# First step of two triangular inverses: masked in the triangle's own layout, transposed once

### What does this kernel compute?

```python
a = jnp.where(strict, jnp.einsum("bhncd,bhnsd->bhncs", k_beta, k) * decay, 0.0)
t_inv = lax.linalg.triangular_solve(eye + a, jnp.broadcast_to(eye, a.shape),
                                    left_side=True, lower=True)
u = jnp.einsum("bhncs,bhnse->bhnce", t_inv, v_beta)
w = jnp.einsum("bhncs,bhnsd->bhncd", t_inv, k_beta * jnp.exp(g)[..., None])

# the second recurrence, step by step in the reference
sa = jnp.einsum('bhvk,bhk->bhv', state, a_t)
state = state * w_t[:, :, None, :] + sa[..., None] * b_t[:, :, None, :] + v_t[..., None] * k_t[:, :, None, :]
```

### What does the change do?

The first step reads A untransposed. VectorE multiplies the even columns of each 64x64 triangle by a subdiagonal mask (the odd columns of the identity) into X, and subtracts X from the identity's even columns in a new tile T0, which is the transpose of the first U. TensorE transposes T0 once, ScalarE copies the result from PSUM into U, and level 1 uses T0 where it used the transposed copy of U. The identity is written into T0 instead of U by GpSimd; T0 shares memory with gm in the delta core, so the next spread into gm waits for the first level's product. In the delta core the masking of block B+1 is placed at step 11 of block B on VectorE. In the recurrence, the masking is placed ahead of the weights split of VectorE that follows the copies of A, and the first gram G1 is placed ahead of the transposes on TensorE. FIRST goes from 2 to 3 and one entry of FILL from 2 to 1. A gap of 48 floats a partition is put ahead of the arena.

```diff
+        sb("arena_gap", [P, 48])
         arena_at = nc.sbuf_base
...
             def start_pe(self, pe, r, h):
-                A = self.A(r)
-                for i, j, f, rows, _ in self.tiles(h):
-                    bank, o = self.turned_bank(h, i)
-                    mm = nc.tensor.matmul(bank[rows, o:o + 64], A[rows, j, rows], ident[rows, rows], start=True, stop=True)
-                mm.then_inc(self.x_psum, 1)
+                p, T0 = self.parts[h], self.T0(r)
+                pe.wait_ge(self.first_t, 4 * self.nth(r, 0, h, 1))
+                for i in range(0, len(p), 2):
+                    pair = T0[:, p[i] // 2].rearrange("p f c -> p (f c)")
+                    if self.halves:
+                        for q in range(2):
+                            rows = slice(64 * q, 64 * q + 64)
+                            mm = nc.tensor.transpose(self.bt[h][q][:, 32 * i:32 * i + 64], pair[rows], ident[rows, rows])
+                    else:
+                        bank, o = self.turned_bank(h, i)
+                        mm = nc.tensor.transpose(bank[:, o:o + 128], pair, ident[:, :])
+                mm.then_inc(self.first_psum, 1)
...
             def x_pe(self, pe, r, l, h):
-                pe.wait_ge(self.u_ready, 2 * self.nth(r, l - 1, h, self.levels))
-                self.turn_pe(U, h).then_inc(self.t_psum, 1)
+                if l == 1:
+                    pe.wait_ge(self.first_u, 2 * self.nth(r, 0, h, 1))
+                else:
+                    pe.wait_ge(self.u_ready, 2 * self.nth(r, l - 2, h, self.levels - 1))
+                    self.turn_pe(U, h).then_inc(self.t_psum, 1)
...
             def start_dve(self, dve, r, h):
+                x = self.X.rearrange("p f j c -> p (f j) c")
+                for f in range(2):
+                    rows = slice(64 * f, 64 * f + 64)
+                    nc.vector.tensor_tensor(x[rows, 0:n, :], A[rows, p[0]:p[0] + n, 64 * f:64 * f + 64:2],
+                                            eye[rows, 1:64:2].unsqueeze(1).broadcast_to([64, n, 32]), ALU.mult).then_inc(self.first_x, 1)
+                dve.wait_ge(self.identity, r + 1)
+                dve.wait_ge(self.first_x, 2 * self.nth(r, 0, h, 1))
+                for f in range(2):
+                    rows = slice(64 * f, 64 * f + 64)
+                    for q in range(2):
+                        turned = slice(64 * q, 64 * q + 64)
+                        nc.vector.tensor_tensor(T0[turned, p[0] // 2:p[0] // 2 + n // 2, f, 0:64:2],
+                                                eye[rows, 0:64:2].unsqueeze(1).broadcast_to([64, n // 2, 32]), x[rows, q:n:2, :],
+                                                ALU.subtract).then_inc(self.first_t, 1)
+
+            def start_act(self, act, r, h):
+                act.wait_ge(self.first_psum, self.nth(r, 0, h, 1))
...
+                    nc.scalar.activation(u, bank.rearrange("p (j c) -> p j c", c=64), ACT.Copy).then_inc(self.first_u, 1)
...
-            FILL = ((1, 2, 1, 1, 1, 1, 1, 1, 1, 2, 1, 1, 1),) + 2 * ((2, 1, 1, 1, 1, 1, 1, 1, 1, 1, 1, 2, 1),) + (
+            FILL = ((1, 1, 1, 1, 1, 1, 1, 1, 1, 2, 1, 1, 1),) + 2 * ((2, 1, 1, 1, 1, 1, 1, 1, 1, 1, 1, 2, 1),) + (
...
-            FIRST = 2
+            FIRST = 3
...
                 elif i == 11:
                     self.last_x_dve(dve, B)
-                else:
+                    if B + 1 < self.NB:
+                        dve.wait_ge(self.g_A_ready, 8 * B + 16)
+                        self.inv.start_dve(dve, B + 1, 0)
...
             def spread_pool(self, pool, B):
                 if B:
-                    pool.wait_ge(self.g_D_psum, 2 * B - 1)
+                    pool.wait_ge(self.inv.u_psum, self.inv.nth(B - 1, 0, 0, self.inv.levels - 1))
...
+            def first_pool(self, pool, B):
+                pool.wait_ge(self.g_D_psum, 2 * B + 1)
+                self.inv.pool(pool, B)
...
                         pe.wait_ge(AC.sem, AC.at["A", 0, 1])
                         pe.wait_ge(DV.sem, DV.at["A", 1, 1])
+                        self.gram_pe(self.ka, self.al, acc[1], i).then_inc(PE.sem, PE.one(("G1", i)))
                         self.inv.start_pe(pe, 0, 0)
```

More of the change, by code:

```diff
@@ L1158, in build, with __init__ @@
         class Inverse:
-            def __init__(self, tag, parts, levels, A, U, T, X, bt, bx, halves=False):
+            def __init__(self, tag, parts, levels, A, U, T0, T, X, bt, bx, halves=False):
                 self.parts, self.levels, self.A, self.U, self.T, self.X, self.bt, self.bx, self.halves = parts, levels, A, U, T, X, bt, bx, halves
+                self.T0 = T0
+                self.first_x = sem(tag + "_first_x")
+                self.first_t = sem(tag + "_first_t")
+                self.first_psum = sem(tag + "_first_psum")
+                self.first_u = sem(tag + "_first_u")
                 self.identity = sem(tag + "_identity")
@@ L1181, in all_done @@
             def all_done(self, r):
-                return 2 * len(self.parts) * self.levels * (r + 1)
+                return 2 * len(self.parts) * (self.levels - 1) * (r + 1)
             def second(self, m, l):
@@ L1194, in pool @@
             def pool(self, pool, r):
-                U = self.U(r)
-                nc.gpsimd.tensor_copy(U[:, :, :], eye[:, :].unsqueeze(1).broadcast_to([P, U.shape[1], 64])).then_inc(self.identity, 1)
+                T0 = self.T0(r).rearrange("p j f c -> p (j f) c")
+                nc.gpsimd.tensor_copy(T0, eye[:, :].unsqueeze(1).broadcast_to([P, T0.shape[1], 64])).then_inc(self.identity, 1)
             def turned_bank(self, h, i):
@@ L1231, in u_pe @@
             def u_pe(self, pe, r, l, h):
-                pe.wait_ge(self.x_ready, 2 * self.nth(r, l, h, self.levels))
-                pe.wait_ge(self.t_ready, self.nth(r, l - 1, h, self.levels - 1))
+                T = self.T0(r) if l == 1 else self.T
+                pe.wait_ge(self.x_ready, 2 * self.nth(r, l - 1, h, self.levels - 1))
+                if l > 1:
+                    pe.wait_ge(self.t_ready, self.nth(r, l - 2, h, self.levels - 2))
                 for i, j, f, rows, turned in self.tiles(h):
-                    mm = nc.tensor.matmul(self.bx[h][i % 2][rows, 256 + i // 2 * 32:256 + (i // 2 + 1) * 32], self.T[turned, j // 2, f, :],
+                    mm = nc.tensor.matmul(self.bx[h][i % 2][rows, 256 + i // 2 * 32:256 + (i // 2 + 1) * 32], T[turned, j // 2, f, :],
                                           self.X[turned, f, j // 2, :], start=True, stop=True)
@@ L1240, in t_act @@
                 p = self.parts[h]
-                act.wait_ge(self.t_psum, self.nth(r, l - 1, h, self.levels - 1))
+                act.wait_ge(self.t_psum, self.nth(r, l - 2, h, self.levels - 2))
                 for f in range(2 if self.halves else 0):
@@ L1253, in x_dve @@
                 mask = lvmask[:, l, :].unsqueeze(1).broadcast_to([P, n, 32])
-                dve.wait_ge(self.x_psum, self.nth(r, l, h, self.levels))
+                dve.wait_ge(self.x_psum, self.nth(r, l - 1, h, self.levels - 1))
                 for f in range(2):
@@ L1268, in start_dve @@
             def start_dve(self, dve, r, h):
-                p = self.parts[h]
-                n = len(p) // 2
-                dve.wait_ge(self.x_psum, self.nth(r, 0, h, self.levels))
-                for q in range(2):
[L1274 to L1284, removed]
+                p, A, T0 = self.parts[h], self.A(r), self.T0(r)
+                n = len(p)
+                x = self.X.rearrange("p f j c -> p (f j) c")
@@ new lines, in start_act @@
+            def start_act(self, act, r, h):
+                p, U = self.parts[h], self.U(r)
+                n = len(p)
+                act.wait_ge(self.first_psum, self.nth(r, 0, h, 1))
+                for q in range(2):
+                    if self.halves:
+                        u, bank = U[:, p[0] + q:p[0] + n:2, :], self.bt[h][q][:, 0:32 * n]
+                    else:
+                        u, bank = U[:, p[0] + q * n // 2:p[0] + (q + 1) * n // 2, :], self.bt[h][0][:, q * 32 * n:(q + 1) * 32 * n]
+                    nc.scalar.activation(u, bank.rearrange("p (j c) -> p j c", c=64), ACT.Copy).then_inc(self.first_u, 1)
@@ L1428, in __init__ @@
                 self.g_zhh = sem("gdn_zhh")
-                self.inv = Inverse("gdn_inv", (range(8),), 6, lambda r: self.A[r % 2], lambda r: self.Uc[r % 2], self.T, self.X,
+                self.inv = Inverse("gdn_inv", (range(8),), 6, lambda r: self.A[r % 2], lambda r: self.Uc[r % 2],
+                                   lambda r: self.gm[:, 0:4, :].rearrange("p j (f c) -> p j f c", f=2), self.T, self.X,
                                    ((aux[0],),), ((aux[1], banks[3]),))
@@ L1838, in dve @@
                 self.grams_dve(dve, 0)
-                self.inverse_dve(dve, 0, 0)
+                dve.wait_ge(self.g_A_ready, 8)
+                self.inv.start_dve(dve, 0, 0)
                 self.norms_dve(dve, 7)
@@ L1844, in dve @@
                     for i, n in enumerate(self.FILL[B]):
```

(43 more changed lines are left out.)

### What did one profiled run look like?

How to read it: one execution, slowest core, us unless ns; L and a number is a source line. 1 busy time by engine, 2 the same in 40 slices (tenths; PEclk the granted TensorE clock), 3 DMA queues, 4 the chain that set the end, 5 groups by cost and what they waited for, 6 DMA issues and landing times.

```text
span 1600.5 us, 27808 instructions
## 1 busy us (share of the span) xinstructions
PE 1585.1 (99%) x11143; PEld 1346.4 (84%) x11143; DVE 1046.7 (65%) x1600; ACT 906.8 (57%) x1383; POOL 266.6 (17%) x233
## 2 busy tenths in 40 slices
PE   9999999999999999999999999999999999999999
PEld 8888888888888888887877788888887787789987
DVE  6665566765556665597666566655657855769973
ACT  6665465655446664596555456554557632566652
POOL 2221001122101220024031001220040200004320
PEclk9999999999999999999999999999999999999999
DMA  8666565566656666553322348666553313456652
GB/s 279 202 190 190 186 198 183 185 192 190 197 171 211 188 194 195 178 162 101 94 81 84 103 146 223 193 189 196 152 168 117 94 31 93 158 176 188 189 185 92
DMA packets 209250, 261.90 MB, mean 164 GB/s; under 512 B 21803, under 2 KB 145122, under 8 KB 209122
## 3 DMA queue, kind: packets, MB, share of 16 engines
q1 hardware_dynamic: 208834, 259.60, 52.3%
q10 hardware_dynamic: 288, 0.52, 0.1%
HBM read 259.01 MB, written 1.05 MB: 162 GB/s over the span
## 4 chain that ended last, share of the span: by engine, by line
PE 91%; DVE 4%; ACT 3%; issue 1%; DMA 0%; POOL 0%; SPq 0%; DVEq 0%; ACTq 0%
PE acc L499 14%; PE acc L501 13%; PE acc L500 13%; PE acc L532 9%; PE acc L538 6%; PE aux L532 5%; PE tr L532 5%; PE tr L538 3%; PE aux L538 3%; PE acc L534 1%; PE aux L499 1%; PE acc L535 1%; PE aux L501 1%; PE aux L500 1%; ACT high L462 1%
## 5 line engine op out<-in xcount | busy, mean ns | idle before, releaser
L472 DVE TENSOR_TENSOR low<-raw,high 128x1024 fp32r<-128x1024 f32 (+1 forms) x488 | 593.0, 1226 | 344.2 <-ACT high L462 343.2
L462 ACT ACTIVATE high<-raw 128x1024 fp32r<-128x1024 f32 (+1 forms) x488 | 508.2, 1049 | 333.3 <-PE acc L501 174.5
L532 PE MATMUL acc<-xhl,high 128*128 128x512 f32 x640 | 199.1, 392 | 0.0
L499 PE MATMUL acc<-high,xhl 128*128 128x512 f32 (+2 forms) x464 | 190.0, 410 | 0.8 <-ACT prod L1772 0.3
L499 PE MATMUL acc<-high,hh 128*128 128x512 f32 x472 | 184.9, 392 | 0.0
L501 PE MATMUL acc<-high,hl 128*128 128x512 f32 x472 | 183.8, 389 | 0.0
L500 PE MATMUL acc<-low,hh 128*128 128x512 f32 x472 | 183.7, 389 | 0.0
L501 PE MATMUL acc<-high,xhl 128*128 128x512 f32 (+2 forms) x464 | 178.6, 385 | 0.0
L500 PE MATMUL acc<-low,xhl 128*128 128x512 f32 (+2 forms) x464 | 177.8, 383 | 0.0
L538 PEld LDWEIGHTS acc<-xhl,low 128*128 128x128 f32 x800 | 144.6, 188 | 26.6
L538 PE MATMUL acc<-xhl,low 128*128 128x256 f32 x800 | 158.1, 279 | 0.0
(11 more groups left out here) (526 smaller groups left out, 2727.2 us busy)
## 6 DMA issues: line engine op xcount, KB each, us to landing
raw<-in_ffn_w_gate_up SPq DMA_DIRECT2D x350, 256.0 KB, 3.3
raw<-in_ffn_w_down SPq DMA_DIRECT2D x176, 256.0 KB, 3.0
raw<-in_gdn_w_in SPq DMA_DIRECT2D x96, 256.0 KB, 3.0
raw<-in_ffn_up SPq DMA_DIRECT2D x88, 256.0 KB, 3.2
raw<-in_w_in SPq DMA_DIRECT2D x72, 256.0 KB, 2.9
raw<-in_sc_w_in SPq DMA_DIRECT2D x48, 256.0 KB, 3.1
raw<-in_ffn_down SPq DMA_DIRECT2D x44, 256.0 KB, 2.9
raw<-in_gdn_w_out SPq DMA_DIRECT2D x32, 256.0 KB, 2.9
```

What stands on the lines that cost most here:

```text
L462: nc.scalar.activation(high[t % HIGHS][:, 0:n], raw[t % RAWS][:, 0:n], ACT.Copy).then_inc(high_ready, 1)
L472: nc.vector.tensor_tensor(low[t % RAWS][:, 0:n], raw[t % RAWS][:, 0:n], high[t % HIGHS][:, 0:n].bitcast(F32), ALU.subtract).then_inc(low_r ...
L499: nc.tensor.matmul(o, a, wh, start=(k0 + kk == 0), stop=False)
L532: nc.tensor.matmul(o, high[t % HIGHS][:, cols], far[:, k0 + kk, :, :].rearrange("p two t -> p (two t)"), start=(k0 + kk == 0), stop=False)
```

### What were the times without the change?

| what | value |
|---|---|
| median of 3 runs | 1601.43 us (1601.16 to 1601.45) |
| profiled execution, own time | 1602.28 us |
| span in its trace | 1600.5 us |
| TensorE busy | 1585.1 us (99%) |
| VectorE busy | 1046.7 us (65%) |
| ScalarE busy | 906.8 us (57%) |
| chain that ended last, share of TensorE | 91% |
| granted TensorE clock | full in all 40 slices |

### Faster or slower?

Slower: a run takes 0.77% more time than it did.

| | before | after |
|---|---|---|
| median | 1601.44 us (1601.16 to 1601.59) | 1614.51 us (1611.14 to 1615.41) |
| ratio to before | | 1.0077, 95% interval 1.0065 to 1.0089 |
| profiled execution, span | 1600.5 us | 1612.8 us |
| TensorE busy | 1585.1 us | 1590.5 us |
| TensorE instructions | 11143 | 10951 |

A forecast was written before the change was run, and what follows sets the result against it. TensorE, busy 99% of the span, was taken as the bound. Terms -4.3 + 1.5 + 0.8 + 0.3 = -1.7 us, with about 1 us of waits also gone some -2.7 us: 1598.7 us, range 1595 to 1602.5.

The forecast's parts named there:

- the delta core would gain about 3 us net: Delta core, four blocks: -4.3 us of turning matmuls, +1.5 and +0.8 of new waits, about 1 us of old waits gone.
- slower by over 0.2%: Whole kernel: outcome given a chance of 0.09, beside 0.42 for faster by over 0.2% and 0.49 for within 0.2%.
- the price of the recurrence's start: Start of the recurrence's inverse: all 2.0 us saved are lost waiting for masking, transposes and copies, +0.3 us net.
- The strongest way to a slower time: Delta core block changes: VectorE masking delays weight splitting and corner writes 1.5 us more each than counted, giving 1604.
- Dropping the turning products: Delta core starts, 32 pass instructions each: removing the separate turning matmuls saves 4.3 us over four blocks.
- new waits: Delta core: some 0.5 us at each of three block changes, +1.5; block 0's masking and later GpSimd spread, +0.8.
- old waits: Waits for the first updates of U: about 1 us of them should also go.

### Why was the prediction wrong?

The measured outcome, 1614.5 us after 1601.4 us, has one main cause: at the start of the recurrence's inverse TensorE now stands idle for 1.98 and 1.18 us within 4 us, and behind this its granted clock is half for some 30 us. With both waits filled by useless products and nothing else altered the kernel took 1602.1 us. With the recurrence's part of the change alone it took 1611.3 us, with the delta core's part alone 1601.6 us.

- The forecast: 1598.7 us, in a range of 1595 to 1602.5, since the delta core would gain about 3 us net and the recurrence lose 0.3 us. Neither the direction nor the range held; slower by over 0.2% had been given a chance of 0.09.
- The step that failed is the price of the recurrence's start: the 2.0 us that its turning products had taken would be lost again in waiting for VectorE and ScalarE, "+0.3 net". The times in it were nearly right: the masking was estimated at 2.9 us and took 3.3 us from its first instruction to its last, and the first product with A was expected at about 1296.0 us and began at 1295.94 us. But the step priced idle time of TensorE as idle time only. It exchanged 2.0 us of work for waits in a stretch that has no weight tiles to hide behind, and took no account of the clock. The 3.2 us of waits started the first product only 0.2 us later; from the gram that yields A to the next weight tile the kernel then took 43.56 us instead of 30.92, since the low clock cost some 12 us. With the waits filled and the clock full the same stretch took 31.21 us, near the +0.3 of the forecast (0.3 us above the kernel before, 0.7 us above the one with the delta core's part alone).
- Nothing in the trace of before showed a low clock, and the forecast does not speak of it. Yet the kernel before, with its one wait there lengthened from 0.66 to 3.01 us, lost its clock and 9.7 us too. The 2.0 us of turning products that the change removed had been part of what kept TensorE occupied at this start: with them it had one wait of 0.66 us there, without them two of 3.2 us together.
- The strongest way to a slower time was put on VectorE's delays at the block changes of the delta core, 1.5 us more at each, "which gives 1604" (three changes on top of 1598.7 us make 1603.2). Those delays exist, but with the delta core's part alone the kernel took 1601.6 us against 1601.5 us.
- In the delta core the terms were the right ones and the waits were undersized. Dropping the turning products was to give 4.3 us, new waits to cost 2.3 us, and 1 us of old waits to go. TensorE's waits rose by 4.8 us in all (2.0 to 6.8 us): 1.65 us in block 0 where its masking is waited for (0.63 before), 0.98 and 1.05 us at two block changes, where VectorE's masking for the next block delays its writes of the off-diagonal quarter of U, 0.88 us for a late read by VectorE ahead of the first change, and 1.1 us (0.2 before) where VectorE scales the values behind the late products. Of the old waits for updates of U, 0.6 us stayed of 1.2, and 0.5 us for a masked product is new. The result was no gain: with this part alone the ratio was 1.0002 (0.9992 to 1.0011).

The Trainium skill, "TensorE: Matmul & The Clock Gate", section "Part 1: The HAM clock gate (the "warmup" mystery)", says that the array's clock is gated by how busy TensorE has been, with full and half rate as the only levels of that gate. The traces here agree: 1.00 and 0.50, and mixtures only where a window holds the change of level.

### What carries over to other kernels?

Work of TensorE that looks removable may be what holds its clock through a dependent chain. Before dropping it, add up the waits that will be left in that stretch, look for the weight tiles or other products that can fill them, and treat a stretch with little else to do as one where a wait costs more than its length. Where a slowdown cannot be explained by the waits, compare the granted clock slice by slice first; filling the suspected wait with useless products separates the clock from the chain in one run.

### What did the runs show of the hardware?

- The clock stays low far longer than the idleness that preceded it: 3.2 us of waits, then about 30 us at half, in which TensorE shows as wholly busy in every window from 1300 us on.
- The moment of the fall was not the same: with the whole change it came at about 1296.8 us, behind waits of 1.98 and 1.18 us; with the recurrence's part alone at about 1294.5 us, behind the first of them (1.99 us) and ahead of the second; with the wait of the kernel before lengthened to 3.01 us, within that wait. One wait of 0.66 us brought no fall in the trace of the kernel before.
- The price was not the same from run to run: 1611.1 to 1615.4 us with the whole change, and with the lengthened wait in the kernel before two runs at 1609.0 us (mean clock 0.996) and two at 1613.4 us (0.992). By an estimate from mean clock and span ((1 - 0.996) x 1607 / 0.5, and the same with 0.992 and 1612) that is some 13 us at half clock in the one and 26 us in the other, of which the trace that was kept shows 24. The kernel before stayed between 1601.2 and 1601.6 us beside the whole change, and between 1601.1 and 1603.1 us beside the other kernels.
- Useless 128x128 products, 2.05 and 1.38 us of them, held the clock at 1.00 at no cost clear of the noise (1602.1 us against 1601.5 us for the kernel before).
